# A 512 KB weight stream through 18 places in plain float32, with the gated delta rule rebuilt on compact blocks and the own tokens' rows made in strips

### What is the reference?

```python
D_MODEL=1024; SEQ=256; GDN_HEADS=8; GDN_DK=GDN_DV=64; GDN_CONV=4
NSA_HEADS=8; PEER_HEADS=8; PEER_NKEYS=128; PEER_TOPK=16          # 16384 experts of 2 x 1024 floats

def hybrid_layer(x, ...):
    h = rms_norm(x, norm_mix)
    qkv, z, beta_in, a_in, q_n, kv_n, gate_n, merge = jnp.split(h @ w_in, _split_points(), axis=-1)
    qkv = silu(causal_depthwise_conv(qkv, conv_w))
    qa, ka, va = jnp.split(qkv, [512, 1024], axis=-1)            # per head of 64
    qa, ka = l2_normalize(qa), l2_normalize(ka)
    beta = sigmoid(beta_in);  g = -exp(a_log) * softplus(a_in + dt_bias)
    oa = gated_delta_rule_chunked(qa, ka, va, g, beta)
    ya = (rms_norm(oa, gdn_norm) * silu(z)) @ w_branch_a
    yb = nsa_attention(q_n, kv_n, gate_n, ...) @ w_branch_b      # compressed, selected, window
    x = x + (sigmoid(gate_a) * ya + sigmoid(gate_b) * yb) @ w_out
    return x + peer_ffn(rms_norm(x, norm_ffn), w_query, sub_keys, expert_u, expert_v)

def gated_delta_rule_chunked(q, k, v, g, beta):                  # g: cumulative log decay in a chunk
    decay = where(lower, exp(g_i - g_j), 0)
    a_mat = where(strict, (k_beta @ k.T) * decay, 0)
    u = triangular_solve(a_mat + I, v * beta);  w = triangular_solve(a_mat + I, k_beta * exp(g))
    attn = (q @ k.T) * decay
    # over the chunks:  v_new = u - w @ S;  o = (q*exp(g)) @ S + attn @ v_new;
    #                   S = S*exp(g_last) + (k*exp(g_last-g)).T @ v_new

def peer_ffn(h, ...):                                            # 8 heads x top 16 = 128 experts a token
    s1, i1 = top_k(sc[:, :, 0], 16);  s2, i2 = top_k(sc[:, :, 1], 16)
    top, sel = top_k(s1[..., :, None] + s2[..., None, :], 16);  gate = softmax(top)
    act = gelu(einsum('td,thkd->thk', h, expert_u[eidx]))
    return einsum('thk,thkd->td', gate * act, expert_v[eidx])
```

### What does the change do?

- The ring has 18 places (9 MB) instead of 8, and 80 tiles go through it. The float32r splits (L912, L1186, L1608) are gone: all products are plain float32 on the tiles as they came.
- x arrives already transposed; the sums of squares over features are a matmul with ones, so the PE transposes of x are gone.
- Own tokens' rows come in strips: four stationaries of 32 tokens write the four 32-partition strips of a bank, each against 128 of the 512 columns of a tile. There is no copy to rows and no turning by matmul after each group; results of 512 columns stand as 128 x 128.
- The delta rule keeps the keys as they come from the convolution and folds their norm into weights of rows (`cc` = beta / sum of squares). The products of keys are made only for the blocks needed (32 x 32 on the diagonal, 32 x 32 beside it, 64 x 64). Decays between blocks are products of vectors of 16 columns instead of a 128 x 2048 array, and only the 16 x 16 blocks have a full table (`D16`). The blocks get to one partition each by VectorE's 32 x 32 transposes, and the two DRAM round trips (`u_scratch`, `t_scratch`) go.
- Sparse attention comes after the delta rule rather than between its levels. The top 16 of the sums are sought among 64 and then 80 candidates instead of 256.
- The gathers use 4 slots of their own and 4 in the ring (before 7 and 1); the dot products are as before. The sum over experts takes 4 products of 256 columns a step instead of 2 of 512.

```diff
-NSLOT = 8
+NSLOT = 18
-SPLIT = list(range(T_KV, T_CMP)) + list(range(T_Z, T_WQ + N_WQ // 2))
-NSPLIT = 4
+ARENA_SLOTS = 4
-EARLY_PAIRS = 7
+EARLY_PAIRS = 4
...
-            def product(b, tile, k0, stationary, first):
-                w = split_done(tile).rearrange("p a (k c) -> p a k c", k=2)
-                for a in range(2):
-                    for k in range(2):
-                        m = mm(bank(b), stationary(k0 + k), w[:, a, k, :], start=first and a == 0 and k == 0, stop=True)
-                m.then_inc(sem("tiles_used"), 1)
+            def project(o, tile, c0, first=False):
+                w = arrived(tile).rearrange("p (k c) -> p k c", k=KT)
+                for k in range(KT):
+                    if first and k % 2 == 0:
+                        pe.wait_ge(sem("hT_ready"), k // 2 + 1)
+                    m = mm(o, w[:, k, :], hT[:, k, c0:], start=(k == 0), stop=(k == KT - 1))
+                m.then_inc(sem("tiles_used"), 1)
+            def strips(b, c0, tile, t, parts):
+                w = arrived(tile + t).rearrange("p (k c) -> p k c", k=2)
+                for k in range(2):
+                    for s in range(STRIPS):
+                        m = mm(ps[strip(s), b, c0:c0 + P], parts(2 * t + k), w[:, k, P * s:P * s + P],
+                               start=(t == 0 and k == 0))
+                m.then_inc(sem("tiles_used"), 1)
...
+            pe.wait_ge(sem("silu_done"), N_K)
+            for p in range(2):
+                for i in range(TT_):
+                    for q in range(HP):
+                        c0 = (256 if p == 0 else 0) + SUB * (HP * i + q)
+                        for b in range(4):
+                            keys = kT[rows_of(p), q, spots(i, b, SUB)]
+                            m = mm(ps[strip(b), 4 + p, c0:c0 + SUB], keys, keys, start=(i + q == 0))
+            m.then_inc(sem("gram_done"), 1)
...
+            pe.wait_ge(sem("t16_ready"), 1)
+            for m16 in range(M16):
+                for b in range(4):
+                    r = strip(b)
+                    m = mm(ps[r, 4, SUB * m16:SUB * m16 + SUB], A32[r, m16, :], T32[r, m16, :], start=(m16 == 0))
+            m.then_inc(sem("y_done"), 1)
+            pe.wait_ge(sem("vb_ready"), 2)
+            token_values(0)
+            pe.wait_ge(sem("y_evac"), 1)
+            pe.wait_ge(sem("attn_ready"), 1)
...
+            gates_z(3)
...
+            for s in range(2):
+                for half in range(2):
+                    compressed(s, half)
...
+            for j in range(2):
+                for t in range(2):
+                    strips(6, P * j, T_B + 2 * j, t, lambda k: obT[:, k, :])
+            pe.wait_ge(sem("oaT_ready"), 1)
+            for j in range(2):
+                for t in range(2):
+                    strips((7, 0)[j], 0, T_A + 2 * j, t, lambda k: oaT[:, k, :])
+            for j in range(2):
+                pe.wait_ge(sem("mix_ready"), j + 1)
+                pe.transpose(bank((4, 1)[j], 0, P), mix[:, j, :], ident).then_inc(sem("mixT_done"), 1)
...
+            query_group(0)
...
+            query_group(1)
+            pe.wait_ge(sem("hrow_ready"), STRIPS)
+            queries_turned(0)
+            queries_turned(1)
+            key_scores(0, 2)
+            query_group(2)
+            query_group(3)
+            queries_turned(2)
+            queries_turned(3)
+            key_scores(1, 5)
...
+                rows = gslot[n % GSLOTS][:, D:2 * D].rearrange("p (g s c) -> p g s c", g=2, s=STRIPS)
+                for s in range(STRIPS):
+                    m = mm(ps[strip(s), 7, 256:512], La[:, n % 2, :], rows[:, :, s, :], start=False,
+                           stop=(n == N_PAIRS - 1))
+                m.then_inc(sem("pairs_used"), 1)
...
+            def convolve(n):
+                tile_done(T_K + n)
+                link(ts(dst, src, par[:, c0 + TAPS - 1:c0 + TAPS], None, ALU.mult))
+                for back in range(1, TAPS):
+                    m = stt(out=dst[:, back:T], in0=src[:, 0:T - back], scalar=par[:, c:c + 1], in1=dst[:, back:T],
+                            op0=ALU.mult, op1=ALU.add)
...
+            link(tt(D163, over(gcsel[:, 0], BLK), each(gcsel[:, 0], BLK), ALU.subtract))
...
+            link(dve.transpose(U2.rearrange("p (s j c) -> p c s j", s=2, c=BLK),
+                               gram.rearrange("p (m s c) -> p c s m", s=2, c=BLK)))
+            tt(A32, gram.rearrange("p (m c) -> p m c", c=SUB), each(cw[:, 0], SUB), ALU.mult).then_inc(sem("a_evac"), 1)
...
+            dve.transpose(T32.rearrange("p m (s r) -> p r s m", s=2), wide.rearrange("p r s c -> p r (s c)"))
+            dve.transpose(TT32.rearrange("p m (s c) -> p c s m", s=2), wide.rearrange("p r s c -> p c s r"))\
+                .then_inc(sem("t16_ready"), 1)
...
+            pool.wait_ge(sem("mix_ready"), 2)
             for n in range(N_PAIRS):
                 if n == ARENA_SLOTS:
                     pool.wait_ge(sem("tiles_used"), N_TILES)
                 pool.wait_ge(sem("rows_chosen"), n // 8 + 1)
```

More of the change, by code:

```diff
@@ new lines, in build @@
+        mixT, h2T = [sb(n, [P, KT, QN]) for n in ("mixT", "h2T")]
+        qrow = sb("qrow", [P, 4, P])
+        keyT = sb("keyT", [P, 2 * H, QN])
+        choice = sb("choice", [P, 640])
+        La = sb("La", [P, 2, QN])
+        dead = TTf.rearrange("p m t -> p (m t)")
+        hrow = dead[:, 0:1024]
+        prod = dead[:, 1024:2048]
+        vb_f = vb.rearrange("p i c -> p (i c)")
+        left = vb_f[:, 0:256].rearrange("p (s k) -> p s k", s=2)
+        cand = vb_f[:, 256:336]
+        ecand = vb_f[:, 336:416]
@@ L430, in project @@
-            def project(b, tile, first=False):
-                w = split_done(tile).rearrange("p a (k c) -> p a k c", k=KT)
-                for a, c in ((0, 0), (1, 0), (0, 1)):
-                    if first and c == 1:
-                        pe.wait_ge(sem("hT_split"), 4)
-                    for k in range(KT):
-                        m = mm(bank(b, 0, T), w[:, a, k, :], hs[:, k, :, c, :], start=(a == 0 and c == 0 and k == 0),
-                               stop=(c == 1 and k == KT - 1))
-                m.then_inc(sem("tiles_used"), 1)
@@ L454, in _ @@
+            for k in range(KT):
+                if k % 2 == 0:
+                    pe.wait_ge(sem("sq_ready"), k // 2 + 1)
+                m = mm(bank(0, 0, T), ones, sq[:, k, :], start=(k == 0), stop=(k == KT - 1))
+            m.then_inc(sem("ss_done"), 1)
+            project(bank(2, 0, T), T_K, 0, first=True)
+            pe.wait_ge(sem("tokb_in"), 16)
+            raw = bank(1, 0, 2 * M16).rearrange("p (a i q) -> p i a q", i=TT_, q=HP)
             for i in range(TT_):
                 for k in range(KT):
-                    m = mm(bank(4 + i, 0, TOK_COLS), hT[:, k, i * P:(i + 1) * P], tokw_s[:, k, :],
-                           start=(k == 0), stop=(k == KT - 1))
@@ L458, in _ @@
-                m.then_inc(sem("tok_done"), 1)
-            pe.wait_ge(sem("extras_in"), 80)
+                    m = mm(raw[:, i], hT[:, k, i * P:(i + 1) * P], tokw[:, k, :].rearrange("p (a q) -> p a q", q=HP),
+                           start=(i == 0 and k == 0), stop=(k == KT - 1))
+            m.then_inc(sem("tokb_done"), 1)
+            for n in range(1, N_K):
+                project(bank(2 + n, 0, T), T_K + n, 0)
+            for n in range(2):
+                project(bank(6 + n, 0, T), T_V + n, 0)
@@ new lines, in _ @@
+            pe.wait_ge(sem("consts_in"), 16)
+            pe.wait_ge(sem("bsel_ready"), 1)
+            pe.wait_ge(sem("grhs_ready"), 1)
+            mm(bank(1, 32, M16), tri, gg)
+            mm(bank(1, 48, M16), ones, gg, start=False)
+            for n in range(3):
+                mm(bank(1, 64 + M16 * n, M16), bsel[:, n, :], gg, start=False)
+            mm(bank(1, 256, 256), ones, grhs.rearrange("p h t -> p (h t)"), start=False).then_inc(sem("gc_done"), 1)
+            for n in range(2):
+                pe.wait_ge(sem("conv_done"), n + 1)
+                project(bank(2 + n, 0, T), T_V + 2 + n, 0)
@@ new lines, in _ @@
+            m.then_inc(sem("gram_done"), 1)
+            pe.wait_ge(sem("conv_done"), N_K + 2)
+            for p in range(2):
+                for i in range(TT_):
+                    for q in range(HP):
+                        c0 = (256 if p == 0 else 0) + SUB * (HP * i + q)
+                        for b in range(3):
+                            m = mm(ps[strip(b), 6 + p, c0:c0 + SUB], kT[rows_of(p), q, spots(i, b, SUB)],
+                                   kT[rows_of(p), q, spots(i, b + 1, SUB)], start=(i + q == 0))
@@ new lines, in _ @@
+            pe.wait_ge(sem("sse_ready"), 1)
+            turned_rows(0, kT, 0, "krows_done")
+            pe.wait_ge(sem("decays_in"), 2)
+            pe.wait_ge(sem("decays_exp"), 2)
+            turned_rows(1, kT, 1, "krows_done")
+            pe.wait_ge(sem("a_evac"), 2)
+            for n in range(N_Q):
+                project(bank(7, 256 + (QN + TAPS - 1) * n, QN + TAPS - 1), T_Q + n, OWN - TAPS + 1)
```

(169 more changed lines are left out.)

1920 lines of the change are left out of this document (731 added, 1189 removed).

### What did one profiled run look like?

The page is one execution under the profiler, slowest core; times in us unless marked ns, Lnnn a source line. Parts: engine busy times, 40 slices in busy tenths (PEclk is TensorE's granted clock), DMA queues, the critical chain, the costliest instruction groups (busy, mean ns, idle before and its releaser), DMA issues.

```text
span 357.9 us, 4664 instructions; the slowest of 8 cores (346.2 to 357.9 us)
## 1 busy us (share of the span) xinstructions
PE 282.7 (79%) x1741; PEld 191.2 (53%) x1741; DVE 235.9 (66%) x447; ACT 143.1 (40%) x239; POOL 145.0 (41%) x104
## 2 busy tenths in 40 slices
PE   0659998875999499999999969999787079666664
PEld 0559987774678378978987747653321012111110
DVE  0789998998797962561144797859166876454444
ACT  4724535733843527764335768510502021000004
POOL 0557861571699503622025344503424127422100
PEclk9978999898999959997579998999979769999999
DMA  7998642343124829955034759964999999999991
GB/s 187 311 335 284 190 151 60 119 176 120 59 42 117 255 37 268 356 211 162 2 110 144 221 172 273 320 260 155 287 332 350 333 353 322 332 345 339 338 355 30
DMA packets 22199, 78.86 MB, mean 220 GB/s; under 512 B 6477, under 2 KB 7269, under 8 KB 18080
## 3 DMA queue, kind: packets, MB, share of 16 engines
q1 hardware_dynamic: 15648, 43.99, 38.7%
q0 software_dynamic: 4960, 33.97, 27.9%
q10 hardware_dynamic: 1568, 0.59, 0.9%
HBM read 78.14 MB, written 0.40 MB: 219 GB/s over the span
## 4 chain that ended last, share of the span: by engine, by line
PE 40%; DVE 26%; DMA 21%; issue 5%; ACT 4%; POOL 1%; ACTq 0%; SPq 0%; POOLq 0%; DVEq 0%
PE ps L373 38%; DMA arena<-in_experts,arena 16%; DVE ws L1186 3%; DVE arena L1346 2%; ACT ws L912 2%; DMA arena<-in_x 2%; DVE hs L1208 2%; DVE arena L1225 2%; DMA ring<-in_stream 1%; DVE arena L1301 1%; DMA u_scratch<-arena 1%; PE ps L427 1%; DMA arena<-u_scratch 1%; POOL ws L1608 1%; DVE arena L1475 1%
## 5 line engine op out<-in xcount | busy, mean ns | idle before, releaser
L1608 POOL TENSOR_TENSOR ws<-ring,ws 128x1024 fp32r<-128x1024 f32 x34 | 84.0, 2476 | 111.4 <-ACT ws L912 111.4
L373 PE MATMUL ps<-arena 128*32 128x512 f32 (+13 forms) x624 | 99.2, 323 | 21.3 <-DVE arena L1563 21.1
L373 PEld LDWEIGHTS ps<-arena 128*32 128x32 f32 (+6 forms) x624 | 53.0, 153 | 69.3 <-DVE arena L1563 36.8
L912 ACT ACTIVATE ws<-ring 128x1024 fp32r<-128x1024 f32 x64 | 65.8, 1053 | 34.1 <-PE ps L373 29.7
L373 PE MATMUL ps<-ws,hs 128*128 128x512 f32 x208 | 60.1, 433 | 10.0 <-DVE ws L1186 8.4
L373 PEld LDWEIGHTS ps<-ws,hs 128*128 128x128 f32 x208 | 41.0, 207 | 21.5 <-DVE ws L1186 6.3
L1186 DVE TENSOR_TENSOR ws<-ring,ws 128x1024 fp32r<-128x1024 f32 x30 | 42.2, 1425 | 12.5 <-ACT ws L912 12.4
L1579 DVE CUSTOM_DVE_ANT_0 arena<-arena 128x1024 f32<-128x1024 f32 x28 | 34.3, 1224 | 22.3 <-DMA arena<-in_experts,arena 22.2
L1700 POOL DMA_INDIRECT arena<-in_experts,arena x28 | 29.6, 1056 | 45.7 <-PE ps L373 28.1
L373 PE MATMUL ps<-hs,ws 128*128 128x256 f32 x288 | 40.0, 304 | 6.5 <-DVE hs L1208 4.1
L373 PEld LDWEIGHTS ps<-hs,ws 128*128 128x128 f32 x288 | 39.0, 212 | 7.5 <-DVE hs L1208 4.4
(11 more groups left out here) (257 smaller groups left out, 272.9 us busy)
## 6 DMA issues: line engine op xcount, KB each, us to landing
ring<-in_stream SPq DMA_DIRECT2D x78, 512.0 KB, 5.9
arena<-in_tokw SPq DMA_DIRECT2D x1, 1088.0 KB, 20.2
arena<-in_x SPq DMA_DIRECT2D x2, 512.0 KB, 6.3
arena<-in_experts,arena POOLq DMA_INDIRECT x28, 17.7
cst<-in_consts ACTq DMA_DIRECT2D x1, 313.0 KB, 9.1
arena<-bias_scratch SPq DMA_DIRECT2D x4, 64.0 KB, 2.0
msk<-in_masks POOLq DMA_DIRECT2D x1, 144.0 KB, 7.9
arena<-in_xown POOLq DMA_DIRECT2D x1, 128.0 KB, 8.8
```

The source lines that it names most:

```text
L373: return pe.matmul(o, lhsT, rhs, start=start, stop=stop, skip_group_check=True)
L912: act.activation(ws[:, ms % NSPLIT, 0, :], slot(n), ACT.Copy).then_inc(sem("hi_ready"), 1)
L1608: pool.tensor_tensor(ws[:, ms % NSPLIT, 1, :], slot(SPLIT[ms]), ws[:, ms % NSPLIT, 0, :].bitcast(F32), ALU.subtract).then_inc(sem("lo_pool ...
```

### What were the times without the change?

| what | before |
|---|---|
| time, median of 3 runs | 360.84 us (360.36 to 361.51) |
| span of the profiled core (0 of 8; cores 346.2 to 357.9) | 357.9 us |
| PE / PEld busy | 282.7 (79%) / 191.2 (53%) |
| DVE / ACT / POOL busy | 235.9 (66%) / 143.1 (40%) / 145.0 (41%) |
| bytes moved | 78.86 MB, mean 220 GB/s; 311 GB/s from 260 to 358 us |
| mean granted TensorE clock of the core | 0.913 |
| high parts on ACT (L912, x64) | 65.8 us, 1053 ns each |
| rests on POOL (L1608, x34) and DVE (L1186, x30) | 84.0 us, 2476 ns and 42.2 us, 1425 ns |
| convolution steps on DVE (L1225, x36) | 28.3 us, 786 ns each |
| dot products on DVE (L1579, x28) | 34.3 us, 1224 ns |

### What was expected?

Gathers bound the part from the first gather; ahead of it the order of work, not one engine. First gather near 170 + 111 + 3 us between span and timed median gives 284, plus 2 for serial stalls: 286 us, range 266 to 312.

### What happened to the run time?

Run time went down by 6.9%.

| | before | changed |
|---|---|---|
| time, median | 361.17 us (360.36 to 361.94, 4 runs) | 335.75 us (334.58 to 336.42, 4 runs) |
| ratio | | 0.9306, 95% interval 0.9269 to 0.9344 |
| span of the slowest core | 357.9 us | 334.3 us (core 4; cores 326.8 to 334.3) |
| first gather starts | 246.3 us | 220.7 us |
| from there to the end of the span | 111.6 us | 113.6 us |

A forecast was written before the change was run, and what follows sets the result against it.

The forecast's parts named there:

- The gather part keeps its 111 us, and all gain must bring the first gather forward.: From first gather to span end: bound by gathers, bytes and dot products unchanged, 111 us kept; first gather 76 us earlier.
- Plain float32 costs 0.48 us for 512 columns, so the twelve column tiles fall from 40 to 23 us.: Twelve column tiles on TensorE: 96 products of 256 columns in about 23 us instead of 40.0, from 4.8 / 10 us.
- Strips take 0.4 us a tile, 60 us become 20.: Own tokens' 52 tiles on TensorE: 8 products a tile, priced from key scores' 16 in 0.74 us; 60 us become some 20.
- Convolution steps near 0.3 us, as single ones took 0.26.: VectorE's convolution steps: from an average of 786 ns to nearer 0.3 us, with GpSimd out of its way.
- The times of the stages.: Ahead of first gather: projections begin near 16 us, solve ends near 65, delta rule near 105, attention near 135, gather near 170.
- the last two stages: After the delta rule near 105 us: attention ends near 135; branches, output, queries and choice add 35.
- A stall while the delta rule holds the ring: Stream ahead of first gather: 42 MB at about 330 GB/s is 127 us, with this stall, partly setting the 35 us.

### Why was the prediction wrong?

**The main cause.** The change took 25.4 us, all of it ahead of the first expert gather (246.3 to 220.7 us; 111.6 and 113.6 us behind it). The ring of 18 places in place of 8 carries most of that: with 8 places and the rest of the change kept the kernel took 353.0 us, so the depth is worth 17.3 us on top of the rest and the whole rewrite of the arithmetic 8.1 us (the depth alone on the old kernel was not tried, and no run tells the parts of the rewrite from each other). The rewrite brings so little because it takes work from VectorE, ScalarE and GpSimd and leaves TensorE, which now sets the order up to 189 us, nearly as much as it had: 188.6 us busy of the first 220, against 209.4 of the first 246.

The forecast of 286 us missed 335.75 by 50 us because it priced TensorE's plain float32 products far too low. With seven eighths of the products of the own tokens' eight query tiles and three quarters of those of the twelve column tiles left out (22.4 and 33.7 us less busy when each was left out alone), the kernel took 296.4 us and the first gather came at 180.3 us; that is 39.3 us of the 50. The run leaves some 4 and 17 us of these products, the forecast had some 3 and 23, so it takes away about 6 us more than the mispricing. The strips, 36.2 us where 20 were forecast, no run shortened. And what these products cost holds their share of a lower clock, of which more below.

**"The gather part keeps its 111 us, and all gain must bring the first gather forward."** Right: 113.6 us.

**"Plain float32 costs 0.48 us for 512 columns, so the twelve column tiles fall from 40 to 23 us."** This is the step that failed. The group that the price was read from had ten records and 4.8 us, and I took the records for products. A plain float32 product leaves two records (the twelve tiles with 96 products show 192), so the same row says 4.8 / 5 = 0.96 us for 512 columns, and 96 products of 256 columns come to 46 us. Measured: 49.7 us, part of it at the lower clock: at a granted clock of 1.00 the 32 records of two such tiles took
```profile
95.64 7.17 PE L303 MATMUL ps<-shared,ring 128*128 128x256 f32 x32
```
which is 0.45 us a product and 43 us for all 96. So plain float32 is no cheaper here than the three float32r passes that it replaced (40.0 us); it only spares the other engines the splitting.

**"Strips take 0.4 us a tile, 60 us become 20."** The same misreading: the sixteen records of 0.74 us for the key scores were eight products, one tile's worth. 52 tiles x 0.74 us = 38 us; measured 12.3 + 14.6 + 5.5 + 1.9 + 1.9 = 36.2 us. The mechanism, overlap of the four strips, was right (0.70 us a tile against 1.16), its price was half of what was measured. The two sets of 52 tiles are not the same, which the forecast passed over: eight of the old ones are the query tiles of the next paragraph, and eight of the new ones are tiles of the experts' query weights that the kernel before took in plain float32 with 512 columns.

**The eight tiles for the own tokens' queries** had no term of their own; I counted them as strips. They are column tiles with 128 x 128 weights for 32 or 35 moving columns, and took 26.3 us (13.7 + 12.6), where eight tiles of the old form cost 8 x 1.16 = 9.3 us. In one long group 64 weight loads fill the time, at a granted clock of 0.50 (start us, us, engine, what):
```profile
69.71 13.78 PEld L303 LDWEIGHTS ps<-shared,ring 128*128 128x128 f32 x64
69.92 13.71 PE L303 MATMUL ps<-shared,ring 128*128 128x35 f32 x64
```
With seven eighths of these products left out the kernel took 313.85 us, 21.9 us less: this one omission is the largest single part of the miss that a run isolates.

**"Convolution steps near 0.3 us, as single ones took 0.26."** The 0.26 us steps were of another shape. The steps of the kernel before, by shape:
```profile
L1225 DVE SCALAR_TENSOR_TENSOR arena<-arena,par 128x256 f32<-128x256 f32 x24 | 21.9, 912 | 0.9
L1225 DVE SCALAR_TENSOR_TENSOR arena<-arena,par 128x32 f32<-128x32 f32 x12 | 6.4, 533 | 0.4
```
The one quoted was a 32-column step. In the changed kernel each of the 24 steps takes 479 to 484 ns. In the kernel before, three of the eight groups of three such steps took 1.5 us, as much, and the other five 3.5 to 3.8. So the slow ones went and the fast ones stayed as they were; that GpSimd's subtractions had slowed them is likely, but no run shows it. The miss of this step mattered only where the column tiles had been cut to a quarter (318.9 us) and TensorE then waited 5.9 us for a convolution.

**The times of the stages.** Projections from 16 us: 18.45. The solve ends near 65: its last transpose ends at 80.3 us (the lines below). The delta rule's end near 105: 160. Attention near 135: 183.4. First gather 35 us later: 220.7, 37 later. So the last two stages, 30 and 35 us, came out as 23 and 37, and the miss arose between 18 and 160 us, where TensorE's products stood in program order ahead of those that the solve had made ready: the first level could begin at 80.3 us by its operands and began at 103.3 (start us, us, what):
```profile
79.30 1.02 DVE L1084 STREAM_TRANSPOSE TT<-U 128x512 f32<-128x512 f32 x1
...
103.33 1.29 PE L303 MATMUL ps<-T,A 32*32 32x32 f32 x128
```
The cuts shortened the work that stands ahead; no run changed the order itself. Two pauses of TensorE between 18 and 160 us, 2.9 and 4.2 us with no wait recorded, had no term either.

**The stream.** "A stall while the delta rule holds the ring" was named, and is there: the DMA share is 0.21 to 0.34 in each 20 us from 60 to 160 us and 0.9 or more behind. It follows TensorE's lateness first, since with 22.4 us less work on the query tiles the first gather came 22.1 us earlier, and with 33.7 us less on the column tiles 18.6 us. With 11.3 MB of the late stream left unloaded the kernel took 327.2 us, so the catching up costs 8.5 us by itself.

**The clock.** I gave it no term. The granted clock is 0.50 (1.2 GHz) from 64 to 88 us and from 128 to 152 us, and from 220 us on, where the gathers set the pace and the part takes 113.6 us where it took 111.6 at a granted clock of 0.92 (260 to 358 us of the kernel before). Ahead of the first stretch TensorE had paused for 2.9 us (60.6 to 63.5); ahead of the second it had been busy without a break since 114.4 us. The same sixteen records for a query tile took 1.97 us at 1.00 and 3.62 us at 0.50:
```profile
123.94 1.97 PE L303 MATMUL ps<-shared,ring 128*128 128x32 f32 x16
...
128.86 3.62 PE L303 MATMUL ps<-shared,ring 128*128 128x32 f32 x16
```
The mean granted clock is 0.80 over the first 220 us of the changed kernel and 0.91 over the first 240 of the one before. By these numbers, with two levels (0.5 and 1.0), that is some 88 and 43 us at the lower one, and at most half of the 45 us more, 22 us, is lost by it: an estimate, and an upper bound. With 35 dummy products put among the small ones the clock stayed low in nearly all of these stretches and the kernel took 339.7 us, so neither the cause of the low clock nor its price is shown by a run. A second estimate, from rows at full clock: 96 products of the column tiles at 0.45 us, eight query tiles at 1.97 us and 52 strip tiles at 0.62 us (sixteen records at 159.05 us) would be 43 + 16 + 32 = 91 us, where the trace has 112 and the forecast some 46 (23 + 3 + 20). By it two thirds of the excess is the wrong counting and a third the clock.

### What carries over to other kernels?

Before a duration per product is taken from a group, divide its count by what the source issues: a plain float32 matmul counts twice, and a group's count may mix shapes. When a rewrite relieves the engines around TensorE, add up TensorE's own work stage by stage first; here the tiles with 32 or 35 moving columns against full 128 x 128 weights went by their weight loads (64 loads in 13.8 us, for 35 columns). Where a stage holds a ring's places while DMA idles, the ring's depth was worth the bytes that it let through: 10 places of 0.52 MB at 334 GB/s are 16 us, and 17.3 us were measured.

### What did the runs show of the hardware that was not expected?

TensorE pauses inside a loop that has no wait. In the changed kernel a run of 32 x 32 products stops between two of them (start us, us, what, idle before):
```profile
109.81 0.36 PE L303 MATMUL ps<-TT,Yb 32*32 32x32 f32 x20
114.41 0.87 PE L303 MATMUL ps<-TT,Yb 32*32 32x32 f32 x48 [4.24 <-issue]
```
TensorE's idle time with no releaser comes to
```profile
PE ps L303 <- issue: 13.1, 5, 4.2
```
and to 12.5 us with the column tiles cut to a quarter; the kernel before, with 1741 TensorE records instead of 2803, has no such row among its waits. The two between 18 and 160 us follow many records issued close together (142 in the 1.43 us ahead of the pause of 2.92 us at 60.55). The Trainium skill, "Runtime: NRT & Kernel Launch", section Instruction fetch mechanics, says that the sequencer fetches blocks of instructions ahead by its own DMA queue, and that the cost of crossing from one block to the next is "mostly hidden". If these pauses are fetches, this trace disagrees with it; no run here shows what they are.
